# One block between two heads' state loops, with the norm's last products and the weight expansion on GpSimd

**Trace summary.** How to read it: one execution, slowest core, us unless ns; L and a number is a source line. 1 busy time by engine, 2 the same in 40 slices (tenths; PEclk the granted TensorE clock), 3 DMA queues, 4 the chain that set the end, 5 groups by cost and what they waited for, 6 DMA issues and landing times. The chain is left out here.

```text
span 3270.4 us, 35061 instructions
## 1 busy us (share of the span) xinstructions
PE 2891.4 (88%) x13359; PEld 1646.8 (50%) x13359; DVE 997.9 (31%) x2121; ACT 488.7 (15%) x840; POOL 94.0 (3%) x150
## 2 busy tenths in 40 slices
PE   8999999889995999999988779978996996989993
PEld 5676766533333777666652254445445443543331
DVE  2102222211113223110055554455545443221113
ACT  2002210211102111001021121111112110031111
POOL 0000000000000000000000000000000000000001
PEclk9999999989997999999988779988997998989996
DMA  5333433588895331443339819936981995389996
GB/s 160 104 116 113 144 112 103 211 318 352 349 385 190 123 120 59 135 130 125 101 121 418 350 66 386 408 133 237 401 355 57 379 409 206 132 327 394 357 380 233
DMA packets 297234, 752.25 MB, mean 230 GB/s; under 512 B 45696, under 2 KB 105676, under 8 KB 287412
## 3 DMA queue, kind: packets, MB, share of 16 engines
q1 hardware_dynamic: 282348, 677.48, 56.3%
q0 software_dynamic: 8960, 65.02, 5.0%
q10 hardware_dynamic: 5792, 7.90, 0.7%
HBM read 676.70 MB, written 199.44 MB: 268 GB/s over the span
## 5 line engine op out<-in xcount | busy, mean ns | idle before, releaser
L2608 DVE SCALAR_TENSOR_TENSOR ring<-ring,small,psum 128x512 f32<-128x512 f32 x512 | 355.7, 744 | 407.5 <-PE psum L2542 406.6
L1255 PE MATMUL psum<-x_norm,ring 128*128 128x320 f32 x1280 | 349.8, 436 | 0.0
L1255 PEld LDWEIGHTS psum<-x_norm,ring 128*128 128x128 f32 x1280 | 245.1, 192 | 103.1 <-issue 3.7
L1957 PE MATMUL psum<-x_norm,ring 128*128 128x320 f32 x1024 | 278.8, 435 | 6.5 <-DMA ring<-in_l_w_up 6.5
L304 PE MATMUL psum<-x_norm,ring 128*128 128x320 f32 x1024 | 277.6, 434 | 4.0 <-DVE x_norm L240 4.0
L1957 PEld LDWEIGHTS psum<-x_norm,ring 128*128 128x128 f32 x1024 | 195.3, 191 | 88.6 <-DMA ring<-in_l_w_up 7.0
L304 PEld LDWEIGHTS psum<-x_norm,ring 128*128 128x128 f32 x1024 | 195.5, 191 | 86.0 <-issue 5.6
L2542 PE MATMUL psum<-ring 72*128 72x512 bf16 x512 | 182.1, 405 | 32.4 <-DVE ring L2608 22.7
L2531 PE MATMUL psum<-ring,x_norm 128*32 128x256 f32 x2048 | 173.7, 413 | 27.3 <-DMA ring<-in_state_mlstm_C 26.6
L699 PE MATMUL psum<-ring,x_norm 128*64 128x512 f32 x896 | 196.6, 594 | 0.0
L699 PE MATMUL psum<-arena,x_norm 128*64 128x512 f32 x768 | 170.5, 599 | 2.6 <-DMA arena<-in_moe_w_up 2.6
(11 more groups left out here) (449 smaller groups left out, 2924.9 us busy)
## 6 DMA issues: line engine op xcount, KB each, us to landing
ring<-in_state_mlstm_C SPq DMA_DIRECT2D x256, 512.0 KB, 7.7
out_s_m_C<-ring SPq DMA_DIRECT2D x256, 512.0 KB, 7.2
ring<-in_l_w_up SPq DMA_DIRECT2D x64, 1024.0 KB
ring<-in_moe_w_gate SPq DMA_DIRECT2D x112, 512.0 KB
ring<-in_moe_w_up SPq DMA_DIRECT2D x112, 512.0 KB
arena<-in_moe_w_down SPq DMA_DIRECT2D x112, 512.0 KB
arena<-in_moe_w_gate SPq DMA_DIRECT2D x96, 512.0 KB
arena<-in_moe_w_up SPq DMA_DIRECT2D x96, 512.0 KB
```

The lines of the kernel that those rows point to most:

```text
L1255: mm = pe.matmul(m.psum[:, t, 0:T], slots[:, s, k, t * P:(t + 1) * P], m.XN[:, KPS * s + k, :], start=(s == 0 and k == 0), stop=(s == SLOT ...
L1957: mm = pe.matmul(m.psum[:, t, 0:T], slots[:, s, k, t * P:(t + 1) * P], m.XN[:, KPS * s + k, :], start=(s == 0 and k == 0), stop=(s == SLOT ...
L2608: dve.scalar_tensor_tensor(part_c, part_c, wcol[:, h, bass.ds(b, 1)], m.psum[:, 5 + e, :], ALU.mult, ALU.add).then_inc(updated, 1)
```

**Timings so far.**

| | before |
|---|---|
| time, median of 3 runs | 3265.99 us (3265.23 to 3268.40) |
| the profiled execution: time, span | 3272.14 us, 3270.4 us |
| TensorE busy | 2891.4 us (88%) |
| VectorE busy | 997.9 us (31%) |
| ScalarE busy | 488.7 us (15%) |
| GpSimd busy | 94.0 us (3%) |
| mean granted clock of TensorE | 0.93 |

**Computes.**

```python
def mlstm_mixer(xn, conv_buf, C0, n0, m0, w_up, ...):
    xm, z = jnp.split(xn @ w_up, 2, axis=-1)
    xc, new_buf = causal_conv(xm, conv_buf, conv_w, conv_b)
    xc = jax.nn.silu(xc)
    q, k, v = blockdiag(xc, wq), blockdiag(xc, wk), blockdiag(xm, wv)
    ...
    h, C, n, m = mlstm_chunked(heads(q), heads(k) * (DH_M ** -0.5), heads(v), ...)
    hn = head_layernorm(h, norm_g)
    out = (hn + skip * xc) * jax.nn.silu(z)
    y = out @ w_down

# one step of mlstm_chunked
s = jnp.einsum('bhtd,bhsd->bhts', qc, kc) * jnp.exp(Dm - mt[..., None])
num = wprev[..., None] * jnp.einsum('bhtd,bhde->bhte', qc, C) + jnp.einsum('bhts,bhse->bhte', s, vc)
den = wprev * jnp.einsum('bhtd,bhd->bht', qc, n) + jnp.sum(s, axis=-1)
h = num / jnp.maximum(jnp.abs(den), jnp.exp(-mt))[..., None]
C = wC[..., None, None] * C + jnp.einsum('bhsd,bhse->bhde', kc * wS[..., None], vc)
n = wC[..., None] * n + jnp.einsum('bhs,bhsd->bhd', wS, kc)
```

**Modification.** The three blocks ahead of a head's loop become one. The loop's block no longer waits for its stores and leaves the last step of the sequences' numerator to the next block; who overwrites a slot waits for its store instead. GpSimd expands the weights and makes the last three products of the head norm, ScalarE the two scalings by column ahead of them. The first three state slots are loaded after the norm's second sum, two more and the first down weights after the norm's last product. Cut to its core:

```diff
+            def _(sp):
+                if norm:
+                    norm.stored(sp, (3, 4, 5))
+                    norm.load_z(sp)
+                    sp.wait_ge(norm.summed, 2)
+                for c in range(3):
+                    load_state(c)
+                if norm:
+                    sp.wait_ge(norm.applied, 1)
+                for c in range(3, HC - LAG):
+                    load_state(c)
+                if h:
+                    load_down(sp, 0)
+            @block.gpsimd
+            def _(pool):
+                if h:
+                    pool.wait_ge(m.prompt_c_stored[0], 16 + base)
+                expand(pool, h, range(HC), expanded)
...
+                if norm:
+                    norm.combine(pool)
+            @block.tensor
+            def _(pe):
...
+                mm.then_inc(spread, 1)
                 if norm:
+                    norm.turn_num(pe, num_tok)
+                project(range(0, 3))
+                if norm:
+                    norm.sum(pe)
+                project(range(3, HC))
+                pe.wait_ge(kept, 2 * HC)
...
+                if norm:
+                    norm.sum_squares(pe)
...
             @block.scalar
...
                 if norm:
+                    norm.keep_num(act, num_tok)
...
+                keep_qk(range(HC))
+                if norm:
+                    norm.square(act)
+                    norm.scale_x(act)
...
+                if norm:
+                    norm.take_root(act)
+                    norm.scale_skip(act)
...
             @block.vector
...
+                if norm:
+                    norm.add_num(dve, rden)
...
+                keep_v(range(0, 4))
+                if norm:
+                    norm.centre(dve)
+                keep_v(range(4, HC))
                 dve.wait_ge(scored, 1)
...
-                if norm:
-                    norm.apply(dve)
...
+                dve.drain().then_inc(k_weighted, 1)
+                if norm:
+                    norm.variance(dve)
...
                 split(k_f[:, :, T_P:T], krep, True)
+                if norm:
+                    norm.invert(dve)
...
+    def combine(self, pool):
+        pool.wait_ge(self.inverted, 1)
+        pool.wait_ge(self.scaled, HC)
+        pool.tensor_tensor(self.x, self.x, self.mean.unsqueeze(1).to_broadcast([P, HC, T]), ALU.mult)
+        pool.drain()
+        pool.wait_ge(self.scaled, 2 * HC)
+        pool.tensor_tensor(self.x, self.x, self.xc, ALU.add)
+        pool.drain()
+        pool.wait_ge(self.z_landed, 16)
+        pool.tensor_tensor(self.x, self.x, self.z, ALU.mult)
+        pool.drain().then_inc(self.applied, 1)
...
-                for c in range(HC):
-                    sp.wait_ge(stored[c], 16 * B)
-                for e in range(2):
-                    sp.wait_ge(c_stored[e], 16 + 16 * B)
...
-                pe.drain().then_inc(num, 1)
-                pe.wait_ge(num_kept, 1)
-                for half in range(2):
-                    for r in range(2):
-                        mm = pe.transpose(m.psum[:, 0, (2 * half + r) * P:(2 * half + r + 1) * P],
-                                          num_tok[:, half, r * P:(r + 1) * P], m.ident[:, :])
-                mm.then_inc(num, 1)
```

More of the change, by code:

```diff
@@ L138, in __init__ @@
         self.y_landed = [nc.alloc_semaphore(f"y_landed{j}") for j in range(3)]
+        self.state_stored = [nc.alloc_semaphore(f"state_stored{c}") for c in range(DH // P)]
+        self.prompt_c_stored = [nc.alloc_semaphore(f"prompt_c_stored{e}") for e in range(2)]
         self.x_rows = nc.dram_tensor("x_rows", [T, D], F32).ap()
@@ L1777, with __init__, stored, keep_num @@
 class HeadNorm:
-    def __init__(self, m, xm, xc, h, summed, centred, sqd, root, z_landed):
-        self.m, self.h, self.z_landed = m, h, z_landed
-        self.z = view(m.xn, 0, HC, T)
+    def __init__(self, m, xm, xc, h, signals, banks):
+        self.m, self.h, self.banks = m, h, banks
+        self.z = view(m.ring, 11264, HC, T)
         self.x, self.xc = xm[:, h * HC:(h + 1) * HC], xc[:, h * HC:(h + 1) * HC]
         self.sq = view(m.ring, 8192, HC, T)
-        self.mean = view(m.ring, 8192 + HC * T, T)
-        self.summed, self.centred, self.sqd, self.root = summed, centred, sqd, root
+        self.mean = view(m.ring, 13824, T)
+        (self.num_kept, self.num_turned, self.num_added, self.summed, self.centred, self.sqd, self.root, self.z_landed,
+         self.scaled, self.inverted, self.applied) = signals
+    NAMES = """num_kept num_turned num_added summed centred sqd root z_landed scaled inverted applied""".split()
+    def stored(self, engine, chunks):
+        for c in chunks:
+            engine.wait_ge(self.m.state_stored[c], 16 * B * (self.h + 1))
+    def keep_num(self, act, num_tok):
+        act.copy(num_tok.rearrange("p a e -> p (a e)"), self.m.psum[:, 0, :]).then_inc(self.num_kept, 1)
+    def turn_num(self, pe, num_tok):
+        pe.wait_ge(self.num_kept, 1)
+        for half in range(2):
+            for r in range(2):
+                mm = pe.transpose(self.m.psum[:, 0, (2 * half + r) * P:(2 * half + r + 1) * P],
+                                  num_tok[:, half, r * P:(r + 1) * P], self.m.ident[:, :])
+        mm.then_inc(self.num_turned, 1)
+    def add_num(self, dve, rden):
+        dve.wait_ge(self.num_turned, 1)
+        turned_num = self.m.psum[:, 0, :].rearrange("p (g r j t) -> p g r j t", g=2, r=2, j=4)
+        for half in range(2):
+            for r in range(2):
+                t0 = T_P + 32 * half
+                dve.tensor_tensor(self.x[:, r:HC:2, t0:t0 + 32], turned_num[:, half, r],
+                                  rden[:, t0:t0 + 32].unsqueeze(1).to_broadcast([P, 4, 32]), ALU.mult)
+        dve.drain().then_inc(self.num_added, 1)
     def load_z(self, sp):
@@ L1792, in sum @@
     def sum(self, pe):
+        pe.wait_ge(self.num_added, 1)
         for c in range(HC):
-            mm = pe.matmul(self.m.psum[:, 6, 0:T], self.m.ones[:, :], self.x[:, c, :], start=(c == 0),
+            mm = pe.matmul(self.m.psum[:, self.banks[0], 0:T], self.m.ones[:, :], self.x[:, c, :], start=(c == 0),
                            stop=(c == HC - 1))
@@ L1805, in square @@
     def square(self, act):
+        self.stored(act, (0, 1, 2))
         for c in range(HC):
@@ L1812, in sum_squares @@
             pe.wait_ge(self.sqd, c + 1)
-            mm = pe.matmul(self.m.psum[:, 7, 0:T], self.m.ones[:, :], self.sq[:, c, :], start=(c == 0),
+            mm = pe.matmul(self.m.psum[:, self.banks[1], 0:T], self.m.ones[:, :], self.sq[:, c, :], start=(c == 0),
                            stop=(c == HC - 1))
@@ L1829, in invert, with scale_x, scale_skip @@
         dve.reciprocal(self.mean, self.mean)
-        dve.drain()
+        dve.drain().then_inc(self.inverted, 1)
+    def scale_x(self, act):
+        act.drain()
+        for c in range(HC):
+            act.activation(self.x[:, c, :], self.x[:, c, :], ACT.Copy,
+                           scale=param(self.m, "l1_norm_g", self.h * HC + c)).then_inc(self.scaled, 1)
+    def scale_skip(self, act):
+        for c in range(HC):
+            act.activation(self.xc[:, c, :], self.xc[:, c, :], ACT.Copy,
+                           scale=param(self.m, "l1_skip", self.h * HC + c)).then_inc(self.scaled, 1)
+    def combine(self, pool):
[9 more added lines that the diff above has]
+        pool.drain().then_inc(self.applied, 1)
     def apply(self, dve):
@@ L2203, in mlstm @@
         xm_h, xc_h = xm[:, h * HC:(h + 1) * HC], xc[:, h * HC:(h + 1) * HC]
[L2205 to L2212, removed]
-                if norm:
[L2214 to L2276, removed]
-                for c in range(HC):
[L2278 to L2307, removed]
-                    dve.tensor_scalar(s_t[a][0:n, :], m.psum[0:n, 3, t0:end], u_col[0:n, a, h:h + 1], 0.0, ALU.subtract,
-                                      ALU.max).then_inc(arg, 1)
-                dve.wait_ge(scored, 1)
-                q_s = q_f[:, :, T_P:T]
-                dve.tensor_tensor(q_s, q_s, m.psum[:, 6, T_P:T].unsqueeze(1).to_broadcast([P, HC, 64]), ALU.mult)
-                dve.drain()
-                for b in range(B):
-                    dve.tensor_tensor(qn[:, :, b * T_S:(b + 1) * T_S], q_s[:, :, b * T_S:(b + 1) * T_S],
-                                      n0[:, b, h, :].unsqueeze(2).to_broadcast([P, HC, T_S]), ALU.mult)
-                if norm:
-                    norm.apply(dve)
-                dve.wait_ge(scored, 2)
-                for a, (t0, n) in enumerate(TILES):
-                    dve.wait_ge(weight, a + 1)
-                    dve.tensor_tensor(s_t[a][0:n, :], s_t[a][0:n, :], m.psum[0:n, a, 0:s_t[a].shape[1]], ALU.mult)
-                dve.drain()
-                for a, mask in enumerate((m.causal, m.causal, m.causal8)):
-                    n = TILES[a][1]
-                    dve.tensor_tensor(s_t[a][0:n, 0:n], s_t[a][0:n, 0:n], mask[0:n, 0:n], ALU.mult)
-                dve.drain().then_inc(st_done, 1)
```

(219 more changed lines are left out.)

54 lines of the change are left out of this document (17 added, 37 removed).

**After the run.** The kernel now needs 0.92% less time.

The change takes 3236.76 us (3231.68 to 3243.30, 4 runs) against 3267.19 us before: a ratio of 0.9908, 95% interval 0.9887 to 0.9929. Forecast was 3206 us, a gain of 60 us; the gain is 30 us. In a second set of runs, which serves as the base of the experiments, the change took 3233.04 us against 3271.03 us, a ratio of 0.9890 (0.9874 to 0.9907). The profiled execution of the change took 3233.74 us, with a span of 3231.9 us, 38.5 us less than the span before.

What follows compares the result with a forecast made beforehand. Latency was taken to bound the kernel between two heads' state loops. Three stretches at 16 us (48 us), the first head's 10 us and the last norm's 2 us made 60 us, or 3206 us, between 3178 and 3242.

Steps and rivals of the forecast that it cites:

- Stretches between loops are bound by latency: Between two heads' state loops no engine is full: TensorE busy 55.8 us and VectorE 51.7 us of 80 us.
- The joint (the barrier between two blocks) and the wait on the stores ahead of the block: Ahead of the merged block, removing two joints and the stores' wait saves some 4 us of a 9 us window.
- GpSimd needs 17 to 20 us for the three products: Head norm's last products on GpSimd: estimated 5.5 to 6.7 us each, starting after the inverse root at about 48 us.
- The block ends at about 66 us: Merged block between two loops: VectorE's chain ends at 62 to 66 us, GpSimd's near it; block ends at 66, not 80.
- The strongest way to a slower time: GpSimd's products at half speed beside VectorE: block ends at about 90 us, 3280 us in all; chance of slower 0.04.
- Each of three stretches gains 16 us: Between loops: block ends at 66 us instead of 80, plus 4 us at its start, less 2 us; 48 us together.
- the 2 us set against the gain for states and down weights loaded later: In each stretch between two loops, 2 us taken off the gain because states and down weights are loaded later.
- The first head gains 10 us: The first head has no norm and loses two joints, gaining 10 us of its 56.
- The norm of the last head gains 2 us: The last norm, behind the last head's loop, was to gain 2 us.
- GpSimd's expansion of the weights was given no price: VectorE's 24 expansions in the merged block go to GpSimd; the forecast named the move without a time for it.

**Why the prediction was right in direction and wrong in size.**

The forecast was a gain of 60 us, to 3206 us; the median gained 30 us, and the profiled execution 38.5 us. Of the 21.5 us that the latter falls short, 13 lie in the three stretches between two loops, 6 in the first head and 2 at the last norm.

The main cause of the missing gain is that VectorE could not work beside GpSimd's three products, the last steps of the head norm that the change moved there. In each of the three heads with a norm, VectorE's stretch from the sums of the normalizer to the end of the block took 28.0 to 28.4 us, and 15.0 to 15.4 us with GpSimd's products left out: 13.0 us of waiting per head. The kernel without the products, which does not compute this part, took 3196.09 us against 3233.04 us of the change in the same set of runs; with the products done by VectorE it took 3221.28 us. Before the change VectorE did the same last steps of the norm, scalings included, in 10.4 us per head.

- **Stretches between loops are bound by latency, not by an engine: right.** One block in place of three moved TensorE from about 70% busy to nearly full in the first 40 us, with nothing taken from its work, and the stretches became 11.6 us shorter in the mean.
- **The joint (the barrier between two blocks) and the wait on the stores ahead of the block are worth 4 us: right ahead of the second head, too high for the next two.** Before, 5.2 us lay between VectorE's last state update and the second head's block; after, 0.8 us. Ahead of the third and the fourth head about 2.5 us were gained.
- **GpSimd needs 17 to 20 us for the three products: right to within 0.3 us.** They took 16.8 us at 5.6 us each, starting 45 us into the block where 48 us was forecast, and ended 62.4 us after its start. The Trainium skill's page "GPSIMD Engine Reference", section 3.1, has 4497 ns for a `tensor_tensor` of 2,048 float32 elements; scaled to 2,560 that is an estimated 5.6 us, and the trace agrees with 5.57 to 5.62 us.
- **The block ends at about 66 us, where GpSimd's and VectorE's chains end side by side: wrong, and this is the step that failed.** It ended 73.6 us after its start (73.5 and 70.8 us in the two other heads), 11 us behind GpSimd's own end. Each chain by itself kept inside the forecast: GpSimd's ended at 62.4 us, and with GpSimd's products left out VectorE's brought the block to its end at 59.9 us. What failed is their overlap: the forecast set the two side by side as if neither held up the other, with VectorE's durations taken from rows in which GpSimd was idle. Beside the products a VectorE instruction of 64 elements took 5.69 us instead of 0.28 us, and one of 320 elements 5.45 us instead of 0.49 us. Each ended just behind one of GpSimd's products.
- **The collision had been named, but on the wrong engine.** The strongest way to a slower time, by the forecast, was GpSimd's products running at half speed beside VectorE. GpSimd kept its speed, and VectorE waited.
- **Each of three stretches gains 16 us: 11.6 us measured.** With the products on VectorE within the same single block the stretches gain 15.7 us in the mean of three (the starts of the loop blocks 14.8, 18.5 and 13.8 us closer together than before), and the kernel takes 3221.28 us, 0.9851 of the time before. So the merging alone is worth about what the forecast gave to the whole change, and moving the products to GpSimd gave back 12 us. That the 15.7 us come so near to 16 is luck in part: that block ended 69.3 us after its start and not at 66, and the 2 us set against the gain for states and down weights loaded later were not lost, as each head's loop, from GpSimd's first instruction in it to VectorE's last state update, took within 0.8 us of its time before.
- **The first head gains 10 us: 4 us measured.** Its block ran 50.9 us where 46 us was forecast. From the weighting of the scores to its end VectorE worked 24.5 us in one row without a pause. Before, the same steps, joint included, took 27.5 us: the merge took away little but the joint. The projection kept its pace of 1.6 us for a chunk.
- **The norm of the last head gains 2 us: none measured.** The last step of the numerator, which before overlapped the wait on the stores, now stands inside that block; the tail took 36.1 us against 34.9 us.
- **GpSimd's expansion of the weights was given no price: right.** The 24 take GpSimd 8.6 us and took VectorE 4.9 us in the first head before, but with the expansion back on VectorE the ratio was 0.9899 (0.9880 to 0.9918), which cannot be told from the change's own 0.9908 and 0.9890.

Why VectorE waits is told by which instructions grew. Beside GpSimd's whole, uncut products, reductions from SBUF (2.29 and 0.68 us) and a copy from PSUM (0.48 us) kept their length, while those with two inputs in SBUF ended with GpSimd's instruction. The Trainium skill's page "SBUF — State Buffer", section "Who interferes with whom", says that a VectorE instruction with two SBUF inputs contends with a GpSimd instruction that reads SBUF, that `tensor_reduce` does not, and that whoever starts first holds the shared port pair for its whole instruction. The trace agrees in all three: 5.69 us, 2.29 us, and ends 0.1 to 0.4 us behind GpSimd's. By that rule, read beside the instructions that run next to GpSimd's products, the forecast would have had VectorE stand for most of the 17 us.

Cutting GpSimd's work into pieces is only half a cure. With 24 pieces of 320 elements the three waits fell to 0.1 to 0.5 us each, yet the kernel gained 9.6 us of 37: VectorE's next instructions, among them copies within SBUF (0.69 us for three became 2.67), met the pieces. Three copies took the time of three pieces, 0.9 us each: the two engines took turns. The pieces took 22.0 us where the whole products had taken 16.8, an estimated 19.7 us of it at the pace of pieces that met no such instruction.

Left open: where the lower gain of the first set of runs (30.4 us against 38.0 us in the second) comes from was not traced; the intervals of the two ratios overlap. An order of VectorE's instructions that puts only reductions and reads of PSUM beside GpSimd's products was not tried.

**What to carry to other kernels.**

Work moved from VectorE to GpSimd was not taken off VectorE's time here, because VectorE's next instructions read two operands from SBUF, and with the work in pieces the copies within it waited too: look at what runs beside the moved work before adding up two chains, and take its price from rows where both engines work. A short instruction whose profiled length is many times that of the same shape elsewhere, and which ends with another engine's instruction, is a wait that the profile counts as busy. Where VectorE is the tail, waiting beside the slower engine can cost more (13.0 us here) than the 8.5 us saved. The expansion of the weights, which went to GpSimd at a time when VectorE was idle or took an input from PSUM, held nothing up (VectorE's four products of the numerator beside it took 0.89 us, as before without it), and brought no gain that could be measured either.

**What the runs showed of the hardware.**

- A VectorE sum of 64 elements with both inputs in SBUF took 5.69 us beside a GpSimd product of 2,560 elements and 0.27 us without it; in none of three heads did VectorE get in before the end of GpSimd's instruction.
- VectorE's state updates in the loops, with one input in SBUF and one in PSUM, took 744 ns in the mean before and after, with none above 750 ns, though GpSimd's products of 666 ns run beside some of them.
- With short GpSimd pieces both engines lose: GpSimd's product of 320 elements took 0.86 us beside VectorE's reductions, where an eighth of a whole product is 0.70 us, and up to 1.30 us beside its instructions with two SBUF inputs and its copies, and VectorE's bfloat16 copy within SBUF rose from 287 to 926 ns in the mean.
